# Named function sets on ScalarE, and two small products of a hybrid encoder step placed later

**Profiler page.** One profiled execution on the slowest core, in us unless ns is written; L12 is line 12 of the kernel. 1 busy time (PEld: TensorE's weight loads), 2 busy tenths in 40 slices (PEclk: granted clock), 3 DMA queues, 4 the chain that ended last, 5 costly groups with the idle time before them and its releaser, 6 DMA issues. The chain is left out here.

```text
span 4642.9 us, 80266 instructions
## 1 busy us (share of the span) xinstructions
PE 4522.6 (97%) x32774; PEld 4439.4 (96%) x32774; DVE 2550.5 (55%) x3539; ACT 1264.1 (27%) x1321; POOL 1561.5 (34%) x732
## 2 busy tenths in 40 slices
PE   8999999989999999999999999999999999999998
PEld 8999888889996999999999999999999999999998
DVE  4445556552322232655677777700006988989895
ACT  4233344432312231222221121212123222222223
POOL 0000001021000100233333333333337878777763
PEclk9999999999999999999999999999999999999999
DMA  3243433345573556644445665665457889888883
GB/s 138 92 153 116 152 118 123 107 160 173 179 218 122 174 175 200 214 157 149 158 148 184 191 183 173 184 215 175 151 160 300 346 325 348 335 319 346 312 327 139
DMA packets 520147, 921.26 MB, mean 198 GB/s; under 512 B 33072, under 2 KB 408240, under 8 KB 446256
## 3 DMA queue, kind: packets, MB, share of 16 engines
q1 hardware_dynamic: 221488, 616.81, 37.9%
q10 hardware_dynamic: 270336, 134.25, 10.8%
q0 software_dynamic: 28160, 167.87, 9.1%
HBM read 820.28 MB, written 232.72 MB: 227 GB/s over the span
## 5 line engine op out<-in xcount | busy, mean ns | idle before, releaser
L254 PE MATMUL pu<-xhi,whi 128*128 128x272 f32 x7456 | 1551.0, 289 | 31.5 <-DVE xlo L484 12.9
L254 PE MATMUL pu<-xhi,wlo 128*128 128x272 f32 x7456 | 1546.5, 289 | 0.0
L254 PE MATMUL pu<-xlo,whi 128*128 128x272 f32 x7456 | 1542.7, 288 | 0.0
L254 PEld LDWEIGHTS pu<-xhi,whi 128*128 128x128 f32 x7456 | 1176.1, 189 | 35.7 <-issue 24.6
L254 PEld LDWEIGHTS pu<-xlo,whi 128*128 128x128 f32 x7456 | 1176.8, 189 | 0.0
L254 PEld LDWEIGHTS pu<-xhi,wlo 128*128 128x128 f32 x7456 | 1169.5, 190 | 0.0
L238 ACT CAST whi<-raw 128x2048 fp32r<-128x2048 f32 x397 | 757.2, 1907 | 1356.7 <-PE pm L254 731.4
L243 POOL TENSOR_TENSOR wlo<-raw,whi 128x2048 fp32r<-128x2048 f32 x128 | 611.1, 4775 | 1192.8 <-ACT whi L238 1192.8
L243 DVE TENSOR_TENSOR wlo<-raw,whi 128x2048 fp32r<-128x2048 f32 x269 | 679.9, 2528 | 476.6 <-ACT whi L238 468.7
L254 PE MATMUL pu<-chi,whi 128*128 128x384 f32 (+1 forms) x1056 | 357.6, 339 | 28.7 <-issue 10.7
L1247 ACT ACTIVATE h_out<-pu 128x544 f32<-128x544 f32 x128 | 80.2, 626 | 1040.1 <-PE pu L254 1040.1
(11 more groups left out here) (328 smaller groups left out, 4816.7 us busy)
## 6 DMA issues: line engine op xcount, KB each, us to landing
raw<-units SPq DMA_DIRECT2D x397, 1024.0 KB, 6.1
v_rows<-units ACTq DMA_DIRECT2D x512, 256.0 KB, 6.8
h_s<-h_out SPq DMA_DIRECT2D x128, 272.0 KB, 3.6
gate_s<-table SPq DMA_DIRECT2D x12, 2048.0 KB, 9.5
coef_in<-h_s SPq DMA_DIRECT2D x64, 384.0 KB, 9.0
gate_in<-gate_s SPq DMA_DIRECT2D x64, 384.0 KB, 6.4
x<-xT SPq DMA_DIRECT2D x8, 1088.0 KB, 6.9
q_s<-q_out SPq DMA_DIRECT2D x32, 272.0 KB, 4.8
```

The source lines that it names most:

```text
L254: ins = nc.tensor.matmul(out, w, xs[b][m == 1], start=(first and n == 0 and m == 0), stop=(last and n == len(terms) - 1 and m == 2))
```

**Starting point.**

| | us |
|---|---|
| median of 3 runs (4639.0 to 4641.56) | 4641.11 |
| the profiled execution | 4644.73 |
| its span | 4642.9 |
| PE's matmuls, busy | 4522.6 |
| DVE, busy | 2550.5 |
| POOL, busy | 1561.5 |
| ACT, busy | 1264.1 |

**Change tried.** In `residual_and_projection` the cast of the unit after (0,0) goes ahead of the last square and the last upper tile on ACT, the cast of the unit after (0,1) ahead of Ln and Exp, the lower part of that unit ahead of the first `scale_out` on DVE, and `total` from the middle of the unit (0,0) to behind the first term of the unit (0,1). In the hidden stage `pe_scores` goes from the last term of a stretch's unit 0 to the middle of its unit 1.

```diff
+ROOTS, GATES, HIDDEN = "natural_log_exp_and_others", "silu_and_others", "gelu_and_others"
 # z stage, ScalarE
+            nc.scalar.preload_act_table_set(ROOTS)
             split_hi(act, 0, 1, 0)
...
             nc.scalar.activation(scale, scale, ACT.Exp, scale=-0.5).then_inc(scale_ready, 1)
+            nc.scalar.preload_act_table_set(GATES)
 # act_decays
+        nc.scalar.preload_act_table_set(ROOTS)
         act.wait_ge(g_chain, 4)
 # q, k, v stage, ScalarE
+            nc.scalar.preload_act_table_set(GATES)
             act.wait_ge(set_loaded, 32)
...
+            nc.scalar.preload_act_table_set(ROOTS)
             act.wait_ge(total_ready, 2)
...
+            nc.scalar.preload_act_table_set(GATES)
             act.wait_ge(cat_parked, 32)
 # residual_and_projection, ScalarE
                 if split:
                     split.act(act)
+                nc.scalar.preload_act_table_set(ROOTS)
...
-                square(LAST, 1)
-                upper(KT - 1)
...
                 project(0, 0)
+                square(LAST, 1)
+                upper(KT - 1)
+                project(0, 1)
                 act.wait_ge(total_ready, run + 3)
...
                 nc.scalar.activation(rinv[:], rinv[:], ACT.Exp, scale=-0.5).then_inc(scale_ready, 1)
-                project(0, 1)
 # VectorE
+                ahead(base2, 0, 1)
                 dve.wait_ge(scale_ready, run + 3)
                 scale_out(0, 0)
-                ahead(base2, 0, 1)
 # TensorE
                 def operand_ready(k):
-                    if k == KT // 2:
-                        total(pe)
                     pe.wait_ge(next_lo, rows + k + 1)
...
-                product(base2, 0, 1)
+                product(base2, 0, 1, before=lambda k: total(pe) if k == 1 else None)
 # hidden stage, TensorE
-                if (m, n) == (0, KT - 1):
+                if (m, n) == (1, KT // 2):
                     pe_scores(pe, t)
 # hidden stage, ScalarE
+        nc.scalar.preload_act_table_set(HIDDEN)
         with act.Fori(0, NCH) as t:
...
                     nc.scalar.activation(ex[:], v2[:], ACT.Exp).then_inc(exped, 1)
+                    nc.scalar.preload_act_table_set(HIDDEN)
 # the end, ScalarE
         pairs(act, pair_act)
+        nc.scalar.preload_act_table_set(ROOTS)
         for w in range(VU):
...
-        nc.scalar.activation(scaled[:, 0, 0:1], vecs[:, V_EPS:V_EPS + 1], ACT.Ln)
         root(act, 1)
 # DeltaNet stage, ScalarE
         def _(act):
+            nc.scalar.preload_act_table_set(ROOTS)
             for n in range(BEHIND, AHEAD):
```

**Outcome.** New time over old: 0.9943, so faster.

The changed kernel takes 4613.11 us (median of 4 runs, 4607.59 to 4620.14) where the kernel before, run beside it, takes 4641.34: a ratio of 0.9943, with a 95% interval of 0.9931 to 0.9954, so 0.57% faster. The forecast was 4616, with 4609 to 4625 as its range.

What follows compares the result with a forecast made beforehand. PE bounds the kernel, multiplying for 97% of the span, so only its waits and low clock count. Terms 12.6 + 5.4 + 2.0 + 2.0 + 1.7 + 1.3 = 25.0 us, taken from 4641.11, gave 4616; range 4609 to 4625.

Steps and rivals of the forecast that it cites:

- The residual blocks: Both passes through `residual_and_projection`: PE's wait for POOL's sum and low clock go, 6.5 + 6.1 = 12.6 us.
- the wait for `xlo` at term 15: Sign of a wrong prediction: PE waiting there in the residual blocks, where 0.8 us of slack was foretold.
- Rival (b): Residual blocks: term 15 is late, a wait of 2 us in each run, 4620 us; chance 0.11.
- The DeltaNet chunks: Three prompt chunks: without the loads PE's waits for DVE's matrix A close, 5.4 us.
- The sample's chunk: Loads gone: 2.0 us at its wait for A, 2.0 at its end; clock counted nothing, bound 2.7.
- The clock at chunk 2: Start of DeltaNet chunk 2: clock 0.83 over 10 us recovers as the waits close, 1.7 us.
- The q, k, v stage: GATES loaded ahead of the wait for the memory's DMA, so PE's wait for the first cast shrinks: 1.3 us.
- The hidden stage: Moved scores: the 2.73 us wait for `qt` goes but becomes a longer wait at the next unit: 0.
- rival (a): Hidden stage: row copies issued sooner delay unit 2's load, up to 4.6 us, 4620.6 us; chance 0.12.
- rival (d): Hidden stage: DVE's routing outgrows its 7.7 us of slack and bounds, slower, up to 4656 us; chance 0.02.
- rival (c): Named sets don't act, the builder still places its own loads: only the 12.6 comes, 4628.5 us; chance 0.05.
- The end: Kernel's end: ROOTS load before a cast offsets loads removed from `root`: 0, from 1.3 us lost to 1 gained.

Runs made afterwards that it cites:

- run 0: Not an experiment: the first of the two passes through `residual_and_projection` within one execution; 397.6 us in the kernel before, 392.5 in the changed one.
- run 1: Not an experiment: the second of the two passes through `residual_and_projection` within one execution; 399.9 us in the kernel before, 393.9 in the changed one.
- the seventh run: Changed kernel with residual-block casts, last square and lower parts in the old order, only the summed squares' product left moved: 4621.8 us, ratio 0.9964 to the kernel before.
- the second: Kernel before with only the named function sets and their loads, and the early Ln removed: 4624.4 us, ratio 0.9972.
- the third run: Kernel before with only the router's scores moved from unit 0 to the middle of unit 1: 4635.98 us, ratio 0.9995.
- The first: Kernel before with only the new order in the residual blocks (cast, squares, total): 4624.73 us, ratio 0.9972.
- the fourth: Changed kernel with x written to HBM in eight pieces between units of the fourth stretch: 4603.12 us, ratio 0.9925 to the kernel before.
- the sixth: Changed kernel with ACT's row copies issued behind the odd units, x still written in one piece: 4607.51 us in one run.
- the eighth run: Changed kernel with x written in eight pieces, tile 15's parts made first, the end's load inside an ACT wait: 4605.09 us, ratio 0.9926 to the kernel before.

**Why the prediction was right, point by point.**

**The residual blocks, 12.6: 11.3.** Run 0 gave 397.7 - 392.4 = 5.3, not 6.5, run 1 399.9 - 393.9 = 6.0 (6.1). The mechanism is the one told, but the wait for `xlo` at term 15, which the prediction had named as a sign of being wrong, is there. Mis-sized was "DVE `lower(15)` from 1203.4 to 1204.1", with 0.8 us ahead of term 15. It takes 1.89 us, since POOL's sum runs at that moment (0.78 in the seventh run, where the sum is over by then); 0.8 - (1.89 - 0.77) = -0.3, and PE waited 0.23 and 0.72. Of the 1.2 us that run 0 lacks, that is a small part. The 3.5 us were the long wait of one execution (the second and third runs, with the old order, have 3.14 and 3.15), and a wait for `wlo` 29 us into the run, where nothing was edited, is 1.02 us in the changed kernel against 0.48, 0.41 and 0.94 in those three. Rival (b) had the place right and the size (2 us) too large.

**The DeltaNet chunks, 5.4: 5.8** (255.2 to 249.4, and 249.3 with the named sets alone). Right. **The sample's chunk, 2.0 + 2.0: 6.4.** Both waits gave 2.0 and 2.3; what failed is "there a wait of about 2.5 us remains, and I take nothing". Two waits remained, 1.33 and 1.24, and the clock came back, for 2.2; the bound of 2.7 held it.

**The clock at chunk 2, 1.7: nothing for the median.** The first and third runs, with the old loads, take 85.06 and 85.07 us there; only the profiled execution took 86.70. I had made an accident of one execution a term. The forecast took the whole sum off the median of the runs (4641.11), not off that execution (4644.73), so the 1.7 stay in it as an error.

**The q, k, v stage, 1.3: nothing.** From the stage's start to its third unit, whose wait is the new one, the third run needs 26.3 us (241.29 to 267.56), the changed kernel 26.4 (241.42 to 267.78). I priced the wait and did not ask when the next load lands: the mistake that I avoided at the hidden stage.

**The hidden stage, 0: 0.** The wait for `qt` went and came back as 7.25 us, inside the 6 to 8 foretold (counted from the load of the keys, unit 2 starts 0.7 us sooner, 29.4 against 30.1, and the stage is no shorter for it); the third run shows the edit worth nothing, the fourth why, and the sixth that rival (a) is worth some 0.5 us here. **Routing:** 7.4 us are left, 7.7 were foretold; rival (d) is nowhere. **The names** act: rival (c) falls with the load count. The load's 1283 ns agree with the Trainium skill (ScalarE: Activation LUTs, section "What ACT_TABLE_LOAD costs"); the drain that it adds does not show, since the two loads at the end of the sample's chunk gave 2.28, not 4.6.

**The end, 0: a loss of 0.6** (40.2 to 40.8), inside its bounds: the load in front of the cast counts for more than the two removed from `root`, and in the eighth run, where it lies in a wait, the end takes 38.6.

The sum is 11.3 + 5.8 + 6.4 - 0.6 = 22.9, against 25.0 foretold and 27 to 28 by the medians. The forecast's nearness to the median is thus in part luck: its terms missed in both directions (1.3, 1.7, 1.3 and 0.6 us too much, 2.4 and 0.4 too little), and some 4 us are not placed.

One profile of each kernel can't place them, since the stages without an edit scatter by as much (attention 89.3 to 93.2, values 1097.6 to 1104.5 over all twelve traces). Much of that scatter is low clock. In the values 15.4 us of full speed are lacking before, 8.5 in the changed kernel and 11.9 in its repetition; without them the stage takes 1088.4, 1089.1 and 1090.2, and over all twelve 1088.4 to 1091.6, a spread of 3.2 us instead of 6.9. Each execution's mean granted clock is on record too: 0.9888 on average in 45 executions of the kernel before, 0.9913 in nine of the changed one, which is 52 and 40 us of full speed lacking. Those 12 us are more than the 3.0 + 3.0 + 1.7 of the prediction, though a part of them lies beside waits and is no gain of its own. Whether the change itself makes the clock fall less often in stages that it doesn't edit isn't shown: the seventh and eighth runs, whose values are the same code, lack 15.4 us there again. So the 4 us stay open.

**What to carry to other kernels.**

A wait that goes is worth only what the next unit can take: ask for each when the following operand's load lands, and which instruction is queued behind the one you delay. When a few microseconds hang on the clock in one trace, look at a second execution before you count them. Loads of function sets matter where an engine waits behind them: 53 fewer were worth 12 us, all of it in the chunk ends, and where one was put in front of a cast instead, at the kernel's end, 0.6 were lost.

**What the runs showed of the hardware.**

**VectorE and GpSimd hold each other up.** A tile's lower part takes 0.77 us on DVE and the sum of squares 1.35 on POOL when each is alone; where POOL's sum began beside `wlo` and ran on beside tile 15's lower part, they took 1.89 and 2.66. In the seventh run the same two instructions don't meet:

```profile
1182.57 1.37 POOL L312 TENSOR_TENSOR sumsq<-sumsq,squares 128x544 f32<-128x544 f32 x1 [17.20 <-ACT squares L307]
```
```profile
1187.17 0.78 DVE L1045 SCALAR_TENSOR_TENSOR xlo<-x,vecs,xhi 128x544 fp32r<-128x544 f32 x1
```

The times of the changed kernel fit one waiting for the other's end: `wlo` ends at 1186.32, and 1.35 later is 1187.67, near the sum's end at 1187.55. That is an estimate from two rows, not a test. In the eighth run, where POOL began first (1182.57), it was `wlo` that grew, from 2.29 to 3.45:

```profile
1182.68 3.45 DVE L244 TENSOR_TENSOR wlo<-raw,whi 128x2048 fp32r<-128x2048 f32 x1
```

The Trainium skill (GPSIMD Engine Reference, section "1. Specifications") says that GpSimd shares its interfaces to SBUF with VectorE and contends with instructions of two SBUF inputs; `wlo` and `xlo` have two, and the rows agree.

**The clock can fall with no wait ahead of it.** In the seventh run PE counts as busy for all of the 60 us before this window and in it, and yet (first the seventh run, then the same place, counted from the last wait of 1.17 us, in the changed kernel):

```profile
4514.30:4524.30 10.00, 10.00 (x59) 10.00 (x58) 4.41 (x6) 0.51 (x1) 0.00 (x0) 0.76 0.27 105
```
```profile
4505.30:4515.30 10.00, 10.00 (x71) 10.00 (x70) 5.01 (x7) 0.55 (x1) 0.00 (x0) 1.00 0.29 105
```

What PE does there isn't its usual work, though: between products of 384 columns it makes 32 short ones of 32 columns, in both kernels.

```profile
4516.79 4.31 PE L1619 MATMUL pu<-consts,row_sum 128*128 128x32 f32 x32
```
```profile
4507.84 3.65 PE L1619 MATMUL pu<-consts,row_sum 128*128 128x32 f32 x32
```

The clock falls beside these in nine of the twelve traces, the repetition of the changed kernel among them, and not in the changed kernel's first and in those of the fourth and the sixth run. Such falls, in some executions and not in others, are a part of the scatter in which the last 4 us are hidden.
